# Moving the mixer's weight-remainder subtractions from VectorE to GpSimd in a two-layer hybrid trunk

## The diff under test

All 136 weight subtractions of the two mixers are issued by POOL, in one row in order of the quarters, each waiting for its `hi_ok`. The `lo.to` calls on DVE that emitted them are gone. DVE still does the subtractions of the dense part, of the two ple stages and of the experts. Ahead of the first one it does after a mixer, it waits until POOL has done the last of the mixer's (`split_ok`). The two first subtractions of the dense part now stand ahead of the last step of the out loop, where four of them stood spread over its last four steps; the ple stage's run-ahead stops at its own eight quarters, and two instead of five of them are emitted ahead of the dense part's last addition. POOL's routing constants follow behind its 136 subtractions.

```diff
+        def split_phase(eng, l, first, end):
+            if phase_q[(l, first)]:
+                eng.wait_ge(split_ok, phase_q[(l, first)])
+            for g in range(phase_q[(l, first)], phase_q[(l, end)]):
+                split_lo(eng, g)
...
+            split_phase(pool, 0, "mix", "ffn")
+            split_phase(pool, 1, "mix", "ffn")
             pool.wait_ge(h_mixed, KT * DEPTH)
...
                 for k in range(0, KT, 2):
-                    if n == 0:
-                        lo.to(k // 2)
...
-                    lo.to(phase_q[(l, "mix")] + 4 * c + 9)
                     dve.wait_ge(qk_squared, 6 * l + i + 1)
...
                 for c in range(KT):
-                    if c >= 4:
-                        lo.to(phase_q[(l, "mix")] + 45 + c - 3)
...
                 for g in range(3 * KT):
                     s = g - FIRST_UNIT
-                    lo.to(phase_q[(l, "mix")] + 12 + g + 5)
...
                 for j in range(KT):
-                    lo.to(phase_q[(l, "mix")] + 60 + j + 5)
+                    if l % 2 == 0 and j == KT - 1:
+                        dve.wait_ge(split_ok, phase_q[(l, "ffn")])
+                        lo.n = phase_q[(l, "ffn")]
+                        lo.to(lo.n + 2)
                     wait_full(dve, l, "out", j)
...
-                lo.to(phase_q[(l, "ple")] + 5)
+                lo.to(phase_q[(l, "ple")] + 2)
...
-                    lo.to(phase_q[(l, "ple")] + j + 5)
+                    lo.to(phase_q[(l, "ple")] + min(j + 5, KT))
...
                 extra_jobs()
+                dve.wait_ge(split_ok, phase_q[(l, "ffn")])
                 split_gathered(0)
```

More of the change, by code:

```diff
@@ L1380, in mixer @@
                         conv(l, g - FIRST_UNIT - 2)
-                lo.to(phase_q[(l, "mix")] + 36 + 5)
                 dve.wait_ge(pv_taken, UNITS * (l + 1))
@@ L1386, in mixer @@
                 for j in range(KT):
-                    lo.to(phase_q[(l, "mix")] + min(36 + j + 5, 45))
                     wait_full(dve, l, "pa", j)
@@ L1396, in mixer @@
                 for j in range(KT):
-                    lo.to(phase_q[(l, "mix")] + 44 + j + 5)
                     bk, n = place[(l, "lg", j)]
@@ L1404, in mixer @@
                 for j in range(KT):
-                    lo.to(phase_q[(l, "mix")] + 52 + j + 5)
                     wait_full(dve, l, "pb", j)
```

## The computation

```python
def reference(x, p, ...):
    h = x
    for i in range(2):
        xn = rmsnorm(h, mix_norm[i])
        q, k, v, lx, lg, ga, gb = split(xn @ w_in[i])
        y_a = sliding_window_attention(head_rms(q), head_rms(k), v, bias, mask, sinks[i])
        y_b = rg_lru_branch(lx, lg, conv_w[i], ...)   # conv width 4, scan, * gelu(lg)
        merged = sigmoid(ga) * (y_a @ w_proj_attn[i]) + sigmoid(gb) * (y_b @ w_proj_lru[i])
        h = h + merged @ w_out[i]
        xn2 = rmsnorm(h, ffn_norm[i])
        h = h + (swiglu(xn2, ...) if i % 2 == 0 else moe_ffn(xn2, ...))
        xn3 = rmsnorm(h, ple_norm[i])
        h = h + sigmoid(xn3 @ ple_gate_w[i]) * (p[i] @ ple_proj_w[i])
    return h
```

## Where the time went without the edit

| what | value |
|---|---|
| median of three runs | 1977.99 us |
| profiled execution, its own time | 1977.99 us |
| span of its trace | 1976.1 us |
| PE busy | 1852.5 us, 94% |
| PEld busy | 1621.5 us, 82% |
| DVE busy | 1488.7 us, 75% |
| ACT busy | 1191.0 us, 60% |
| POOL busy | 2.4 us |
| mean granted TensorE clock | 0.97 |

### One profiled run, no edit

How to read it: one execution, slowest core, us unless ns; L and a number is a source line. 1 busy time by engine, 2 the same in 40 slices (tenths; PEclk the granted TensorE clock), 3 DMA queues, 4 the chain that set the end, 5 groups by cost and what they waited for, 6 DMA issues and landing times. The chain is left out here.

```text
span 1976.1 us, 29743 instructions
## 1 busy us (share of the span) xinstructions
PE 1852.5 (94%) x10906; PEld 1621.5 (82%) x10907; DVE 1488.7 (75%) x2029; ACT 1191.0 (60%) x1601; POOL 2.4 (0%) x15
## 2 busy tenths in 40 slices
PE   6988898999988989888999999999999999999977
PEld 5866898999987868887888888888888888888867
DVE  7585776555557774947988989889898998988954
ACT  4546643333434558326777777777777777777742
POOL 0000000000000000000000000000000000000000
PEclk8999998999999999988999999999999999999988
DMA  7332352535524323525988989889799898998950
GB/s 287 124 115 111 122 204 113 229 129 219 207 86 147 120 86 129 193 91 201 376 349 342 380 308 384 341 335 385 305 380 373 311 378 307 377 375 310 384 193 22
DMA packets 36789, 485.40 MB, mean 246 GB/s; under 512 B 4048, under 2 KB 6368, under 8 KB 7136
## 3 DMA queue, kind: packets, MB, share of 16 engines
q1 hardware_dynamic: 34272, 481.93, 63.6%
q10 hardware_dynamic: 2432, 2.31, 0.4%
HBM read 483.15 MB, written 1.07 MB: 245 GB/s over the span
## 5 line engine op out<-in xcount | busy, mean ns | idle before, releaser
L1593 DVE TENSOR_TENSOR w_lo<-raw,w_hi 128x1024 fp32r<-128x1024 f32 x672 | 775.8, 1219 | 73.4 <-ACT w_hi L743 72.6
L743 ACT ACTIVATE w_hi<-raw 128x1024 fp32r<-128x1024 f32 x672 | 665.0, 1054 | 104.6 <-DMA raw<-in_moe_w 66.6
L441 DVE TENSOR_TENSOR w_lo<-raw,w_hi 128x1024 fp32r<-128x1024 f32 x236 | 283.8, 1221 | 147.0 <-ACT w_hi L436 140.1
L845 PE MATMUL work<-w_hi,bias_r 128*128 128x512 f32 x896 | 356.8, 398 | 4.3 <-DVE w_lo L1593 4.3
L847 PE MATMUL work<-w_hi,bias_r 128*128 128x512 f32 x896 | 350.3, 391 | 0.0
L845 PE MATMUL work<-x_r,w_hi 128*128 128x256 f32 x1088 | 324.9, 299 | 26.6 <-DVE x_r L1201 16.2
L846 PE MATMUL work<-w_lo,bias_r 128*128 128x512 f32 x896 | 349.9, 390 | 0.0
L846 PE MATMUL work<-x_r,w_hi 128*128 128x256 f32 x1088 | 314.6, 289 | 0.0
L847 PE MATMUL work<-x_r,w_lo 128*128 128x256 f32 x1088 | 314.1, 289 | 0.0
L436 ACT ACTIVATE w_hi<-raw 128x1024 fp32r<-128x1024 f32 x236 | 243.1, 1052 | 107.2 <-PE work L847 55.6
L845 PEld LDWEIGHTS work<-x_r,w_hi 128*128 128x128 f32 x1088 | 215.2, 198 | 38.1 <-issue 30.5
(11 more groups left out here) (270 smaller groups left out, 2290.1 us busy)
## 6 DMA issues: line engine op xcount, KB each, us to landing
raw<-in_moe_w SPq DMA_DIRECT2D x168, 2048.0 KB, 9.7
raw<-in_mix_w SPq DMA_DIRECT2D x34, 2048.0 KB, 8.2
raw<-in_dense_w SPq DMA_DIRECT2D x21, 2048.0 KB, 8.3
raw<-in_ple_w SPq DMA_DIRECT2D x4, 2048.0 KB, 10.8
areaK<-in_ple_p SPq DMA_DIRECT2D x2, 1024.0 KB, 9.5
hT<-in_xT SPq DMA_DIRECT2D x1, 1024.0 KB, 5.4
gate_a<-bias_line ACTq DMA_DIRECT2D x1, 1024.0 KB, 6.8
areaB<-bias_line ACTq DMA_DIRECT2D x1, 1024.0 KB, 9.2
```

Source lines behind the costliest of these rows:

```text
L441: eng.tensor_tensor(unit(w_lo, g), raw_part(g), unit(w_hi, g).bitcast(F32), ALU.subtract).then_inc(split_ok, 1)
L743: act.activation(w_hi[u][:, :], raw[n % RING][:, (i % 4) * QUARTER:(i % 4 + 1) * QUARTER], ACT.Copy).then_inc(hi_ok, 1)
L845: pe.matmul(out, stat[0], move[0], start=start, stop=False, skip_group_check=True)
L1593: dve.tensor_tensor(w_lo[u][:, :], raw[n % RING][:, (i % 4) * QUARTER:(i % 4 + 1) * QUARTER], w_hi[u][:, :].bitcast(F32), ALU.subtract).th ...
```

## Expected

PE was taken as busy 252 of 288 us in layer 0's mixer, with DVE's subtractions delaying it in three patterns. Terms 6.5 + 3.6 - 3 + 20 + 7 = +34 on 1977.99 gave 2012 us; range 1925 to 2040.

## On the chip

Change in run time: +1.9%.

The changed kernel takes 2017.45 us (median of four runs, 2014.29 to 2018.54), the kernel before 1977.92 us (four runs, 1977.44 to 1978.39). The ratio is 1.0192, with a 95% interval of 1.0179 to 1.0204: by the medians of four the change makes the kernel 39.5 us slower. All sixteen runs on record of the changed kernel lie between 2013.32 and 2018.54. The forecast was 2012.

What follows compares the result with a forecast made beforehand.

Steps and rivals of the forecast that it cites:

- The price of one instruction: One POOL subtraction of 1024 columns was taken to last 2.3 us, ends 1.22 and 4.6; PE uses a quarter in 2.88.
- rival C: POOL is slow, 4.6 us per subtraction, so POOL ends last in the mixers: slower, 2050 us; chance 0.07.
- In turn: POOL's subtraction and DVE instructions reading two tiles exclude each other, each 2.3 us lost to DVE; forecast's choice, chance 0.58.
- rival A: POOL and DVE run side by side, POOL's 2.3 us hidden everywhere: -57, faster, 1921 us; chance 0.22.
- Rival B: Partial exclusion: ring steps gain, convolution steps, first norm and recurrence come out even, pb costs 7: -16, 1962 us; chance 0.13.
- Term 1 and 2: First norms of both layers: POOL's subtractions lie beside the norm and delay it, +6.5 us in layer 0, +3.6 in layer 1.
- Term 3: Attention, both layers: convolution steps +7.6 a layer, two-block steps without convolution -7.2, one-block steps -2; -3 us in all.
- the ring: Two-block attention steps without convolution, a circular wait through ACT, DVE and PE: 6.13 to 4.8-4.9 us, -1.2 each, six steps.
- Term 4: Recurrence: POOL's 13 subtractions (29.9 us) alternate with DVE's chain ahead of pb; +10 a layer taken, +13 computed, +20 in all.
- Term 5: pb loop: a product costs the memory 3.3 us where PE needs 2.88; 3.4 a layer, +7 us in all.
- the out loop: Loop behind pb: DVE reads PSUM and one tile there, so no cost was predicted.
- Term 6: Moved ffn and ple subtractions and added waits on `split_ok`: 0 us, as DVE sits idle or POOL is already done.

## Looking back

### Why the prediction was right, and where its steps missed

**The price of one instruction.** Predicted 2.3 us from eight times a 128-column cast; measured 2.38 us in the steps where nothing holds POOL up, and a mean of 2.48. PE hardly waited for line 441 (3.2 us in all), so rival C falls. The way to the number was lucky: a tensor_scalar with one input, nearer to the cast, takes 2.82. The Trainium skill (GPSIMD Engine Reference, "Performance versus the Vector engine") had led to an estimate of 2.25; the trace agrees within 6% by the 2.38.

**In turn.** Right, and what carried the forecast: rows of 0.42 us became 2.5 to 2.6, and rival A's 1921 came out only where POOL doesn't read (1920.55). Rival B had the recurrence come out even; it lost 12.2 us a layer. What I had wrong is who is held up: I gave the price to DVE's instructions with two input tiles, and the probabilities' TENSOR_SCALAR and the casts, with one, wait for a whole POOL instruction too. In the attention steps I had counted that wait all the same, against my own rule; there the number is luck. The Trainium skill (SBUF — State Buffer, "Who interferes with whom") says that a two-input DVE instruction contends with a GpSimd instruction that reads this memory and not with one that only writes it. The runs agree on both halves: 0.42 to 2.51 us beside POOL's subtraction, 426 ns beside its memset. By the same section tensor_scalar in its two-port modes contends with GpSimd as well; 687 instead of 284 ns beside the memsets agrees with that. For a POOL instruction with one input, whole-instruction exclusion isn't what was measured: 0.78 us of 2.8.

**Term 1 and 2, the two starts, +10.1.** Measured +9.2: 4.5 where 6.5 was forecast, and 4.7 where 3.6 was. The first norm's end, predicted for 37.1, came at 36.55. But two errors stand in the step. I took PE's wait in the earlier trace rows as one ahead of the next chunk, where it is for the last quarter of the first one: PE began the next chunk at 40.92 instead of 37.75, only 3.2 us later. And I let the norm be all that meets POOL: the nine small steps of the decays behind it meet POOL's next three quarters and take 8.26 us instead of 1.85. The timeline of the changed kernel, DVE and POOL:

```profile
36.55 0.17 DVE L1233 TENSOR_SCALAR decay<-col 128x16 f32<-128x16 f32 x1
38.34 8.26 DVE L1248 SCALAR_TENSOR_TENSOR decay<-decay,small 128x16 f32<-128x16 f32 x9
...
38.21 7.11 POOL L441 TENSOR_TENSOR w_lo<-raw,w_hi 128x1024 fp32r<-128x1024 f32 x3 [7.21 <-ACT w_hi L436]
```

The sum held since these two partly cancel, not since the working was right throughout. Three of the nine met a POOL instruction and took 2.3 us each: an instruction of 0.18 us pays as much as one of 0.42.

**Term 3, attention, -3.** Measured -5.5, and -3.4 more in the gate products behind it, for which I had no term. The steps: 5.94 us with convolution and one block (predicted 6.2), 4.92 in the ring (predicted 4.8 to 4.9), but 6.7 with convolution and two blocks, a form that I hadn't kept apart; and the first three steps, which I had as three of the earlier trace rows, together gained 0.4 us where 2 were predicted, as the third has a convolution and took 7.49. I had counted 17 steps where there are 15 between the first unit's bias and the last one's. What made the stage better than forecast is the rest of the steps with a convolution: a layer's seven lost 4.6 us, where 7.6 were forecast for eight. The ring's five gave 7.0, against 7.2 for six; the first of them, at 4.04 us, gave 2.1 of it.

**Term 4, the recurrence, +20.** The right place and mechanism, mis-sized: measured +24.4. In layer 0 pb's fourth pair was ready at 262.65 (predicted 264.2, 251.15 before), +11.5. I had taken 10 of the computed 13, on the thought that some of POOL's could stay behind; none did, all 13 came ahead. Another 0.7 lies between that pair and DVE's first use of the product: 264.41 - 262.65 = 1.76 us, against 252.17 - 251.15 = 1.02 before. PE had stood for 15.95 us, and ran pb's first product at a granted clock of 0.50, 1.2 GHz. The windows of the changed kernel, around pb's first product and in the out loop:

```profile
256.00:264.00 8.00, 6.27 (x24) 5.42 (x25) 6.08 (x14) 0.00 (x0) 0.00 (x0) 0.50 0.04 9
294.00:304.00 10.00, 10.00 (x75) 10.00 (x75) 1.18 (x3) 3.06 (x4) 4.77 (x2) 0.86 0.19 38
```

The experiment that left the recurrence on DVE shows the term's weight: without it and the two stages behind, the mixers end where they did before.

**Term 5 and the out loop, +7 and 0.** pb +7.2, as predicted. But the last split of pb falls due when POOL does out's quarters, and PE waits ahead of out:

```profile
288.75 2.47 DVE L1409 TENSOR_TENSOR gate_a<-gate_a,gate_b 128x256 f32<-128x256 f32 x1
...
292.52 0.39 PE L854 MATMUL work<-areaA_r,w_hi 128*128 128x256 f32 x1 [3.02 <-DVE gate_a_r L1210]
```

Behind that wait the granted clock was 0.86 (the second window above), where the same stage of the kernel before had 1.00. Both layers together lose 5.7 us here, for which the forecast had nothing: I had looked at what DVE reads in the out loop, and not at what hands over to it.

**Term 6, the other edits, 0.** Shown by the kernel without them.

So the forecast of 2012 rests on one right choice (in turn, priced by stage) and on sizes that were off in both directions: +34 predicted, +40.4 at the routed norm, +38.9 in span.

**What stays open.** The stretch behind the routed norm has the same instructions in all these kernels, and takes 1099.3 to 1107.9 us in the profiles. Some six of the eight us are lost behind the last expert's subtractions, and there the granted clock differs. One stretch of 30 us, as far behind the routed norm in both, of the kernel before and of the one with the recurrence on DVE (columns as in the stages above):

```profile
1924.50:1954.50 30.00, 23.66 (x130) 20.74 (x129) 20.79 (x32) 11.31 (x16) 0.00 (x0) 0.83 0.00 1
1924.50:1954.50 30.00, 22.02 (x83) 18.11 (x84) 17.97 (x28) 9.09 (x15) 0.00 (x0) 0.66 0.01 3
```

PE is busy for nearly as long in both and gets through 83 matmuls instead of 130, though these are not all of one size. The kernel with qkv on DVE, the other one with a long tail, has 0.66 there as well, the changed kernel 0.87. So the long tails go with more time at 1.2 GHz; why some kernels get it was not tried. The difference is as large as some of the effects above, which is why they are read at the routed norm and not from the total alone.

### What to carry to other kernels

Before an elementwise step is moved to POOL, ask which DVE instructions will run in its time and price the encounters, not the busy time: each of DVE's with two tile inputs, and here also the casts and TENSOR_SCALARs with one, waits for the rest of a whole POOL instruction with two inputs, however small it is itself. Move only what falls beside DVE's idle time or its reads of PSUM (here six of 68 quarters: 1.0% faster, where all of them cost 1.9%). If more must go, cut POOL's instructions small: four pieces each turned a loss of 39.5 us into a gain of 3.7 (0.2%), though POOL then worked 90 us longer.

### What was unexpected in the hardware

- POOL's tensor_scalar with one input of 128x1024 took 2.82 us, longer than its tensor_tensor with two inputs (2.38 to 2.48), and still held DVE up only for 0.78 us each.
- POOL's memset of 128x1024, 0.97 us, reads nothing, and the mean of DVE's tensor_scalar of 128x128 beside such memsets went from 284 to 687 ns.
- Where both have a row of instructions with two input tiles waiting, POOL and DVE alternate, one instruction of each, both with long pieces (2.57 us) and, nearly, with short ones (0.89 us for POOL, 0.95 for DVE).
- DVE's casts and TENSOR_SCALARs with one input tile are shut out by POOL's subtraction like those with two: 0.43 to 2.44 us, and 2.50 us for a pair.
